# Inverse roots by logarithm and exponential, a reordered attention with its bias added early, and new seams around the feed-forward down projection

**Trace summary.** One profiled execution on the slowest core, in us unless ns is written; L12 is line 12 of the kernel. 1 busy time (PEld: TensorE's weight loads), 2 busy tenths in 40 slices (PEclk: granted clock), 3 DMA queues, 4 the chain that ended last, 5 costly groups with the idle time before them and its releaser, 6 DMA issues.

```text
span 2389.7 us, 32432 instructions
## 1 busy us (share of the span) xinstructions
PE 2103.7 (88%) x12972; PEld 1537.1 (64%) x12972; DVE 1054.4 (44%) x2272; ACT 475.2 (20%) x1208; POOL 27.1 (1%) x43
## 2 busy tenths in 40 slices
PE   5999988888997798999887888698899999789998
PEld 3767744464554574776454444385699987469998
DVE  4745553220121366451112232258477754755545
ACT  1222233110000113210001211136411011442100
POOL 0000000000000000000000000000000000100000
PEclk8999999999999999999999999899999999899999
DMA  9989599999999876079989989931146743213430
GB/s 394 421 348 396 206 420 419 421 420 379 413 412 421 356 321 259 1 286 421 421 337 421 409 358 375 388 152 63 71 167 256 284 170 141 97 39 117 177 124 19
DMA packets 94211, 675.30 MB, mean 283 GB/s; under 512 B 10848, under 2 KB 11136, under 8 KB 12528
## 3 DMA queue, kind: packets, MB, share of 16 engines
q1 hardware_dynamic: 91296, 664.84, 68.4%
q0 software_dynamic: 2048, 5.21, 0.8%
q10 hardware_dynamic: 720, 3.18, 0.3%
HBM read 672.14 MB, written 1.05 MB: 282 GB/s over the span
## 4 chain that ended last, share of the span: by engine, by line
PE 68%; DMA 20%; DVE 8%; issue 2%; ACT 1%; SPq 1%; DVEq 0%; ACTq 0%
PE bank L854 67%; DMA ring<-in_moe_w 19%; DMA ring<-in_w_ada_t 1%; DVE work L2677 1%; SPq L773 1%; ACT work L1614 1%; PE bank L1418 1%; DVE tiny L2662 0%; DVE scratch L2174 0%; DVE work L2690 0%; ACT scratch L1614 0%; DVE work L2670 0%; DVE work L2322 0%; DVE res L2821 0%; PE bank L1258 0%
## 5 line engine op out<-in xcount | busy, mean ns | idle before, releaser
L854 PE MATMUL bank<-ring,work 128*32 128x512 f32 (+2 forms) x2880 | 408.0, 655 | 127.9 <-DMA ring<-in_moe_w 109.5
L854 PE MATMUL bank<-u,ring 128*128 128x256 f32 (+1 forms) x2560 | 468.5, 341 | 23.6 <-ACT u L1614 11.4
L854 PEld LDWEIGHTS bank<-u,ring 128*128 128x128 f32 x2560 | 415.2, 194 | 68.7 <-issue 28.7
L854 PEld LDWEIGHTS bank<-ring,work 128*32 128x32 f32 (+2 forms) x2880 | 120.4, 122 | 370.8 <-issue 369.0
L854 PE MATMUL bank<-scratch,ring 128*128 128x256 f32 (+1 forms) x1648 | 324.9, 351 | 9.9 <-DVE scratch L2777 5.1
L854 PEld LDWEIGHTS bank<-scratch,ring 128*128 128x128 f32 x1648 | 274.5, 193 | 66.9 <-issue 28.7
L1614 ACT ACTIVATE work<-bank 128x512 f32<-128x512 f32 (+2 forms) x124 | 62.5, 506 | 859.2 <-PE bank L854 670.1
L854 PE MATMUL bank<-work 128*128 128x128 f32 (+3 forms) x1296 | 209.1, 330 | 25.6 <-ACT work L1614 7.1
L854 PEld LDWEIGHTS bank<-work 128*128 128x128 f32 (+2 forms) x1296 | 175.6, 197 | 59.9 <-issue 27.4
L854 PE MATMUL bank<-scratch,work 128*128 128x128 f32 (+2 forms) x1200 | 153.5, 296 | 1.1 <-ACT scratch L1614 1.1
L854 PEld LDWEIGHTS bank<-scratch,work 128*128 128x128 f32 (+1 forms) x1200 | 136.0, 189 | 7.8 <-issue 3.7
(11 more groups left out here) (270 smaller groups left out, 2007.7 us busy)
## 6 DMA issues: line engine op xcount, KB each, us to landing
ring<-in_moe_w SPq DMA_DIRECT2D x360, 1024.0 KB, 15.5
ring<-in_w_ada_t SPq DMA_DIRECT2D x52, 1024.0 KB, 10.8
ring<-in_w_ada SPq DMA_DIRECT2D x44, 1024.0 KB, 13.4
ring<-in_w_gate_up SPq DMA_DIRECT2D x44, 1024.0 KB, 5.8
ring<-in_ctx_gate_up SPq DMA_DIRECT2D x22, 1024.0 KB, 17.1
ring<-in_w_down SPq DMA_DIRECT2D x22, 1024.0 KB, 6.8
ring<-in_even_w_in SPq DMA_DIRECT2D x14, 1024.0 KB, 13.6
ring<-in_odd_w_in SPq DMA_DIRECT2D x12, 1024.0 KB, 10.0
```

The costliest lines, as they stand in the source:

```text
L854: return pe.matmul(o, l, r, start=start, stop=stop, skip_group_check=True)
```

**Starting point.**

| | us |
|---|---|
| timed runs, median (lowest to highest of 3) | 2386.78 (2386.75 to 2388.76) |
| the profiled run, its own time | 2391.61 |
| its span in the trace | 2389.7 |
| TensorE matmul busy | 2103.7 (88%) |
| TensorE weight load busy | 1537.1 (64%) |
| DVE busy | 1054.4 (44%) |
| ACT busy | 475.2 (20%) |
| GpSimd busy | 27.1 (1%) |
| granted TensorE clock, mean | 0.959 of full speed |
| DMA | 675.30 MB, mean 283 GB/s |

**Task.**

```python
h = h + gt1 * y                                   # y: the attention's output projection
h = h + gt2 * swiglu(modulate(h, g_ffn, sh2, sc2), w_gate_up, w_down)
# swiglu: (silu(x @ gate) * (x @ up)) @ w_down
# layer 2: s = q k^T * scale, masked to a window of 128, + context scores; softmax with a learned sink
# layer 3: s = q k^T * scale + a bias by relative position, masked, + context scores; softmax
# queries and keys: rms_norm over each head's 64 channels; modulate: rms_norm over 1024 channels
```

**Change tried.**

**Roots.** `inverse_root` (ACT) takes the place of `deviation` and `invert`: Ln of the bank, scaled and with eps, then Exp of -0.5 times it. Both are in the table set `natural_log_exp_and_others`. `table(name)` emits a load of a named set where the program last named another. DVE only waits (`root_ready`).

**Attention.** The output product `aO` of a pair comes one iteration later, but ahead of that iteration's transposes. DVE handles a whole score tile of 128 x 512 in one instruction, which adds the bias (zeros for the context's half), takes the maximum (from the sink on, in layer 2) and frees the bank; ACT then does one exponential of 512 columns from SBUF. In layer 3 the bias tables are masked at the end of an earlier iteration.

**Seams.** The first down slot's two first products are put between the last up panel's products, and its sums on DVE behind that panel's third instruction group; there are three buffers for the down sums in place of two. The first 8 down slots go slot by slot, as before; the last three go product by product, so that the products are complete one after another, and each is added to the residual while the next is computed. `p4` is split over two banks. The output is stored in three pieces.

The core of the diff:

```diff
+            def inverse_root(tile, o, width, n, eps, done=None):
+                table(LOGS)
+                is_filled(act, tile)
+                f(o, B(tile)[:, 0:width], ACT.Ln, scale=1.0 / n, bias=K(eps)).then_inc(moved[bank_of[tile]], 1)
+                is_moved(act, tile)
+                r = f(o, o, ACT.Exp, scale=-0.5)
...
-                deviation(T(name, 1), lnrow, S, D, "eps_ln")
+                inverse_root(T(name, 1), lnrow, S, D, "eps_ln")
...
-                invert(T(name), X(0, S))
+                root_ready(T(name))
...
                 def exps(q):
-                    f(z[:, S:2 * S], B(tS)[:, S:2 * S], ACT.Exp, bias=sm[:, 4:5],
-                      accum_out=sm[:, 6:7]).then_inc(moved[bank_of[tS]], 1)
...
-                    f(z[:, 0:S], z[:, 0:S], ACT.Exp, bias=sm[:, 4:5], accum_out=sm[:, 7:8]).then_inc(soft_e, 1)
+                    f(z, z, ACT.Exp, bias=sm[:, 4:5], accum_out=sm[:, 6:7]).then_inc(soft_e, 1)
...
-                        r = dve.tensor_reduce(sm[:, d, 0:1], B(t)[:, S:2 * S], AX_X, ALU.max)
-                    step(r)
...
+                        r = dve.tensor_tensor_reduce(
+                            out=zbuf[L][(2 * n + d) % 6].rearrange("p (a b) -> p a b", a=2),
+                            in0=B(t)[:, :].rearrange("p (a b) -> p a b", a=2), in1=score_bias(L, h + d, qb), scale=1.0,
+                            scalar=C("sink", h + d, 1) if L == 2 else -3e38, op0=ALU.add, op1=ALU.max,
+                            accum_out=sm[:, d, 1:2])
+                        r.then_inc(moved[bank_of[t]], 1)
...
+                    if L == 3 and n % 2 and n + 1 < HQ:
+                        mask_bias(n + 1)
...
+                p5(GU_PANELS - 1)
+                first_half(0)
+                p3(GU_PANELS - 1)
+                second_half(0)
+                p4(GU_PANELS - 1)
...
+                last("p1", lambda v: v[0][:, 0, 0:512], lambda v: v[1][:, lo])
+                last("p2", lambda v: v[0][:, 1, 0:512], lambda v: v[2][:, lo])
...
+                last("p4", lambda v: v[0][:, 1, 512:768], lambda v: v[4][:, 2], 2)
+                last("p4b", lambda v: v[0][:, 1, 768:1024], lambda v: v[4][:, 2], 2)
...
                     if g + 1 < GU_PANELS:
...
-                    elif g < GU_PANELS:
-                        down_sums(0)
...
+                    elif g < GU_PANELS:
+                        down_sums(0)
                     if g:
                         t = PT(last, "p4")
...
-            is_filled(pool, PT(f"gu2.{GU_PANELS - 1}", "p3"))
-            is_filled(pool, PT(f"gu2.{GU_PANELS - 1}", "p6"))
+            pool.wait_ge(x_done, KT)
             rpb = a["na_rpb"]
+            pool.memset(no_bias, 0.0).then_inc(bias_ready, 1)
...
+            sp.wait_ge(x_done, KT + 4)
+            sp.dma_start(out[:, 0:4], x[:, 0:4]).then_inc(out_done, 16)
+            sp.wait_ge(x_part, 24)
+            sp.dma_start(out[:, 4:8, P:S], x[:, 4:8, P:S]).then_inc(out_done, 16)
             sp.wait_ge(x_done, 2 * KT)
-            sp.dma_start(out, x).then_inc(out_done, 16)
+            sp.dma_start(out[:, 4:8, 0:P], x[:, 4:8, 0:P]).then_inc(out_done, 16)
```

More of the change, by code:

```diff
@@ L1390, in attention @@
             def attention(L):
-                for n in range(HQ + 4):
+                for n in range(HQ + 5):
                     if n < HQ:
@@ L1493, in p4, with operands, part @@
                     product(g, "p4", lambda k: w(k, 1), lambda k: usum[:, 2, k])
-                for g in range(GU_PANELS + 1):
-                    if g < GU_PANELS:
-                        early(g)
+                def operands(i):
+                    pe.wait_ge(hidden_done, HIDDEN_AT[L] + 2 * ((i + FFT // 2) // 2 + 1))
+                    return slot(down_at[L, i]), hidden[:, i], hidden[:, i + FFT // 2], dsum[i % 3], hsum[i % 3]
+                def part(name, i, lhs, rhs, tiles=4):
+                    t = PT(f"down{L}", name)
+                    o = B(t) if i else open_tile(t)
+                    for m in range(tiles):
+                        r = mm(o[:, P * m:P * m + P], lhs[:, P * m:P * m + P], rhs, i + m == 0, False)
+                    return r
@@ new lines, in first_half, with second_half @@
+                def first_half(i):
+                    w, h, h2, d, e = operands(i)
+                    part("p1", i, w[:, 0, 0:512], h[:, lo])
+                def second_half(i):
+                    w, h, h2, d, e = operands(i)
+                    part("p2", i, w[:, 1, 0:512], h2[:, lo])
+                p5(GU_PANELS - 1)
[3 more added lines that the diff above has]
+                p4(GU_PANELS - 1)
+                for i in range(TAIL):
+                    w, h, h2, d, e = operands(i)
+                    if i:
+                        first_half(i)
+                        second_half(i)
@@ L1534, in ffn, with last @@
+                    part("p7", i, w[:, 0, 512:1024], h[:, hi])
                     tokens_ready(1 + i, "t4")
-                    r = part("p4", w[:, 1, 512:1024], e[:, 2])
-                    if i < FFT // 2 - 1:
-                        r.then_inc(down_used, 1)
+                    part("p4", i, w[:, 1, 512:768], e[:, 2], 2)
+                    part("p4b", i, w[:, 1, 768:1024], e[:, 2], 2).then_inc(down_used, 1)
+                ends = [operands(i) for i in range(TAIL, FFT // 2)]
+                def last(name, lhs, rhs, tiles=4):
+                    t = PT(f"down{L}", name)
+                    for m in range(tiles):
+                        for j in range(3):
+                            r = mm(B(t)[:, P * m:P * m + P], lhs(ends[j])[:, P * m:P * m + P], rhs(ends[j]), False, j == 2)
+                    r.then_inc(filled[bank_of[t]], 1)
@@ L1614, in f, with table @@
                 return act.activation(o, i, func, **kw)
-            cnt = {"cent": 0, "x": 0, "u": 0}
+            cnt = {"cent": 0, "x": 0, "u": 0, "root": 0, "table": None}
+            def table(name):
+                if cnt["table"] != name:
+                    act.preload_act_table_set(name)
+                    cnt["table"] = name
+            def inverse_root(tile, o, width, n, eps, done=None):
[4 more added lines that the diff above has]
+                r = f(o, o, ACT.Exp, scale=-0.5)
+                if done is not None:
+                    r.then_inc(done, 1)
+                else:
+                    cnt["root"] += 1
+                    root_nth[tile] = cnt["root"]
+                    r.then_inc(root_done, 1)
             def deviation(tile, o, width, n, eps):
+                table(ROOT)
                 is_filled(act, tile)
@@ L1980, in second @@
                 rms(L, 1, f"rms{L}b")
+                table(SILU)
                 ffn(L)
@@ L2685, in norm @@
                     dve.wait_ge(soft_e, SB0[L] + 2 * n + 2)
-                    step(dve.tensor_reduce(sm[:, :, 10], sm[:, :, 6:9 if L == 2 else 8], AX_X, ALU.add))
-                    step(dve.reciprocal(sm[:, :, 11], sm[:, :, 10]))
+                    if L == 2:
+                        step(tt(sm[:, :, 10], sm[:, :, 6], sm[:, :, 8], ALU.add))
+                    step(dve.reciprocal(sm[:, :, 11], sm[:, :, 10 if L == 2 else 6]))
                     for d in range(2):
@@ L2812, in ffn, with read @@
                     dots_ready(3, "b")
-                def sum_of(o, one, name):
+                def read(name):
                     t = PT(f"down{L}", name)
                     is_filled(dve, t)
-                    return tt(o, one, B(t)[:, :].rearrange("p (a n) -> p a n", a=4), ALU.add)
-                def add_half(c):
-                    for k in range(4 * c, 4 * c + 4):
-                        stt(x[:, k], total[:, k], mod[:, L, 40 + k, 0:1], x[:, k], ALU.mult, ALU.add).then_inc(x_done, 1)
+                    return B(t)[:, :].rearrange("p (a n) -> p a n", a=4)
                 def freed(r, name):
```

235 lines of the change are left out of this document (129 added, 106 removed).

**Forecast.** The prediction took TensorE's uncovered idle gaps, in the attentions hand-overs between DVE, ACT and TensorE, as the bound. Its terms summed to 55.0 us, from 2391.6 profiled to 2336.6; less 4.8 for the timed median, 2332, range 2320 to 2348.

**After the run.** Faster: a run takes 2.4% less time than it did.

The changed kernel takes 2329.65 us (median; 2328.77 to 2331.83), the kernel before 2386.77 beside it: a ratio of 0.976, with a 95% interval of 0.975 to 0.977. I had forecast 2332 in a range of 2320 to 2348. The profiled run after took 2328.77 us, with a span of 2326.9. All medians are of fast runs; one of the four runs of `undo_end` fell into the slower state, 2553.68 us at a granted clock of 0.82, and isn't counted. Beside the experiments the kernel before had medians of 2384.91 to 2386.58, so differences of medians between kernels that were measured at different times are good to about 2 us.

What follows compares the result with a forecast made beforehand.

Steps and rivals of the forecast that it cites:

- differential heads: Layer 1's four exposed roots: first output projection tile at 963.5 in place of 969.19, gain 5.5 us (4.0 to 6.3).
- layer 3's last head norms: Last two head norms before layer 3's scores: Ln and Exp twice, 5.02 us becomes 2.5, gain 2.5.
- layer 2's attention: Period of two steps falls from 7.49 to near 6.15 us, set by TensorE and DVE; gain 9 (4 to 11).
- layer 3's attention: Period of two steps falls from 9.92 to 7.2, later 6.8 us; gain 16 (8 to 18).
- down's end, layer 2 to 3: From layer 2's last down matmul to layer 3's projection, 9.88 us becomes 6.0; gain 3.9.
- down's end, layer 3: From the last matmul to the kernel's end, 8.8 us becomes 3.75; gain 5.1 (4.2 to 5.8).
- rival (a): Attentions stay bound by hand-overs, or in layer 3 by TensorE's lower clock: 13 us less gain, 2345; chance 0.17.
- Rival (b): Layer 3's bias tables come late and DVE waits in each of 7 pairs: 21 us less gain, 2353; chance 0.04.
- one of my signs of being right: On DVE, no reciprocal of 256 columns would be left after the change.
- Rival (d): Each Ln and Exp gets its own table load, costing the 26 head norms: 2365, or slower, 2424 or 2442; chance 0.02 each.
- Cost 0: In the attentions, moving the output product ahead of the transposes, one iteration later, was priced at 0 us.
- Rival (c): Clock may not fall where idle gaps go, three places and layer 3's start: up to 8 us more, 2324; chance 0.17.

Runs made afterwards that it cites:

- undo_end: The changed kernel with the last three down slots computed slot by slot in place of product by product: median 2337.78 us, ratio to before 0.980.
- head_roots: The changed kernel with the 26 head norms of layers 2 and 3 by Ln and Exp too: median 2327.59 us, ratio to before 0.975.
- undo_order: The changed kernel with the output product back behind the transposes and one iteration earlier, in both attentions: median 2337.18 us, ratio to before 0.980.
- all_roots: The changed kernel with every root by Ln and Exp, head norms of layers 2, 3 and context included: median 2321.59 us, ratio to before 0.973.
- split_sets: The changed kernel with each root's Ln and Exp taken from two different table sets, each preceded by a load: median 2353.68 us, ratio to before 0.987.

**Why the prediction was right, and which of its steps weren't.**

The median moved by 57.1, the sum said 55.0. Term by term, from the traces:

| term | predicted | measured |
|---|---|---|
| context roots | 0.5 | 0 to 3, not resolved |
| differential heads | 5.5 | 4.4 |
| layer 3's last head norms | 2.5 | 0.0 |
| two RMS norms | 2.5 | 2.7 |
| switch to Sqrt in layer 2 | no term | -1.0 |
| layer 2's attention | 9 | 10.4 |
| layer 3's attention | 16 | 18.6 |
| up to down, both layers | 10 | 5.3 + 5.3 |
| down's end, layer 2 to 3 | 3.9 | 4.1 |
| down's end, layer 3 | 5.1 | 4.7 |
| clock: first 48 matmuls of the feed-forwards, layer 3's projections | not counted | 0.5 + 1.2 + 1.1 |

**What held.** The bound: TensorE's gaps between its work were what could be won, and the shares of the chain hardly changed. Periods of two steps: 6.05 in layer 2 (forecast 6.15) and 6.30 to 7.03 in layer 3, 6.58 in the mean (6.8), at a clock of 0.97, which rules rival (a) out. Rival (b) is out too: each group of bias tables lands 2.5 to 3.2 us ahead of its masking, where I had allowed 2. The whole-tile instruction starts 0.67 after the one before it, where I had taken 0.68 from one of half the width. After, layer 2, DVE (to hold against the earlier trace rows):

```profile
1660.93 0.75 DVE L2745 CUSTOM_DVE_ANT_0 work<-bank,work,cols 128x512 f32<-128x512 f32 x1
...
1661.60 0.75 DVE L2745 CUSTOM_DVE_ANT_0 work<-bank,work,cols 128x512 f32<-128x512 f32 x1
...
1666.98 0.75 DVE L2745 CUSTOM_DVE_ANT_0 work<-bank,work,cols 128x512 f32<-128x512 f32 x1
```

From the last down product of layer 2 to layer 3's projection it takes 5.75 (6.0 forecast), from the last matmul to the end 4.13 (3.75): the new piece's issue to the end is 3.45 against 4.3 before, so a quarter of the data costs four fifths of the time, the upper end of what I allowed. Between the layers (to hold against the earlier trace rows):

```profile
1919.73 3.62 PE L872 MATMUL bank<-work,const 128*128 128x256 f32 x16
...
1923.39 0.47 ACT L1662 ACTIVATE scratch<-bank,const 128x256 f32<-128x256 f32 x1 [2.35 <-PE bank L872]
1923.90 0.42 ACT L1662 ACTIVATE scratch<-scratch 128x256 f32<-128x256 f32 x1
...
1925.65 4.73 PE L872 MATMUL bank<-u,ring 128*128 128x256 f32 x13 [2.29 <-ACT u L1662]
```

**The wrong step.** "The last two head norms of layer 3 are exposed ... after, Ln and Exp twice": the change doesn't touch them, it keeps `deviation` and `invert` there. I took a function's two names for all its calls. The physics was right, as `head_roots` showed (2.7 for 2.5), but at a kernel that nobody had written. With it one of my signs of being right failed: 26 reciprocals of 256 columns are left on DVE, where I had said none. Rival (d)'s price fell too: its 26 head norms don't pay switches. (d) itself didn't come: there are 34 table loads, and none between Ln and Exp.

**The missing step.** I asked whether each root is exposed, and not which table set its neighbour on ACT uses. A partial conversion put a switch between two norms that had shared a set: 1.0 lost.

**Mis-sized.** The differential heads: from the last square sum to the first tile I had 5.4 of TensorE's work and 0.8, and it took 7.49, since each broadcast and its matmuls start 1.69 after the pair before, with 0.33 of issue ahead of the matmuls that I hadn't counted, and 0.73 of wait for the second root. The period of 9.92 that I took for layer 3 before holds for its last pairs only; the first three periods are 6.30, 7.15 and 8.28. The attentions: right in sum, wrong in cause. I had priced the reordered output product at "Cost 0" in both directions and given the whole gain to the work that goes. `undo_order` shows that 5.5 of layer 2's 10.4 are lost without the order (period 7.11 in place of 6.05), and in layer 3 order and early masking are worth 6.5 together. Without them the stages are ruled by hand-overs, as rival (a) said. The forecast period was right because the reordering lets the stage run near its busiest engines' work, for which I had given no reason.

**The clock.** Rival (c) asked for 8 more from four places. Where it put them, 2.8 came: 48 matmuls that it had at 5.4 us take 7.21 and 6.06, and layer 3's projections are 1.1 shorter, with a granted clock of 0.79 over their first 8 us in place of 0.65.

**Luck.** The wrong step, the missing step and the differential heads took 4.6 from the sum. The clock gave 2.8, layer 3's attention 2.6 and layer 2's 1.4 more than I had. These have nothing to do with each other; that the total came within 2.4 us of the forecast is in part luck.

**What to carry to other kernels.**

Parts that each remove a wait from the same ring of engines can't be priced one by one, nor by undoing one at a time: two that cost 0.5 us each alone cost 6.5 together. Price the stage by its busiest engine's work, and ask separately whether the order lets every engine have something ready while it waits. When a function is converted, list its calls, and look at the table set of the call ahead of and behind each; converting the rest (`all_roots`) was worth another 8 us by the median, of which the stages place 5. Undoing a part prices it against what is left, not against what was there before: `undo_end` came out slower at layer 2's end than the old kernel. What ends a stage is often the order in which the last results become complete, not how many there are.

**What the runs showed of the hardware.**

- A table switch cost 1.29 to 1.30 us from the start of the load to the next activation, in `split_sets` (957.09 to 958.38) and before (955.80 to 957.10), with no time for a drain around it.
- Ln and Exp of 128 x 256 took 0.47 and 0.42 us each, and a Sqrt of the same shape 0.46.
- Identical code in a stage ruled by hand-overs doesn't take identical time: layer 2's attention with the old order took 60.67 us in one kernel and 61.73 in another, with halved tiles 62.62 and 64.24; with the change's attention 55.07 to 56.44.
- The same 48 matmuls at the start of a feed-forward took 6.06 to 8.49 us: 6.06 where the granted clock over their first 8 us was 1.00, 7.09 to 7.69 at 0.79 or 0.80, and 8.49 at 0.62. The passage from up to down took 13.30 or 13.31 us in every kernel that has the new order there, and 18.56 or 18.57 in the two that don't.
- The part that waits for the experts' weights, up to layer 1's last residual, ended between 1527.45 and 1535.64 us in ten runs of the same code. A difference of 3 us there needs medians, and one trace can't place it.
